# Delta rule's inverse built whole from quarter products in each level, without the transposition, with the two directions half a level apart

### What is the reference?

```python
def gated_delta_chunked(q, k, v, beta, g):
    ...
    a_kk = jnp.where(strict, jnp.einsum("bhnid,bhnjd->bhnij", k_beta, k) * decay, 0.0)
    eye = jnp.eye(c, dtype=q.dtype)
    t_inv = lax.linalg.triangular_solve(eye + a_kk, jnp.broadcast_to(eye, a_kk.shape),
                                        left_side=True, lower=True, unit_diagonal=True)
    u = jnp.einsum("bhnij,bhnjd->bhnid", t_inv, v * beta[..., None])
    w = jnp.einsum("bhnij,bhnjd->bhnid", t_inv, k_beta * jnp.exp(gcum)[..., None])
...
def bidir_gated_deltanet(q, k, v, beta, g):
    fwd = gated_delta_chunked(q, k, v, beta[:, :, 0], g[:, :, 0])
    ...
    return fwd + bwd
```

### Which lines change?

A level now gets both matrices by products: Q = 1 - E'TT (VectorE subtracts from the unit matrix as it empties PSUM), then TT = T'Q (`lu`) and T = Q'T (a new step `lv`, 16 quarter products more), which ScalarE copies to `W[d]`. The four transpositions per level and direction go, `lv` comes in the levels 1 to 4, and `t0` also brings the first T by four products of 64x256 with the unit matrix per direction (`tm`). `side` says in which half of the array a product's result lies, which swaps with the level. In the list direction 1 now runs half a level behind direction 0.

```diff
@@ Plan.delta
             o += [("t0",) + k for k in K]
-            for k in range(1, 6):
-                scan = step == 1 and k < 3
-                o += [("lq", k) + c for c in K]
-                if scan:
-                    o += [("s1", l, 0, k - 1)]
+            o += [("lq", 1) + K[0], ("lq", 1) + K[1], ("lu", 1) + K[0], ("lv", 1) + K[0]]
+            if step:
+                o += [("s2", l, 0, 0)]
+            for k in range(2, 6):
+                o += [("lq", k) + K[0], ("lu", k - 1) + K[1], ("lv", k - 1) + K[1]]
+                if step and k == 3:
+                    o += [("s2", l, 0, 1)]
+                if k == 5:
+                    o += [("dr",) + K[0]]
+                o += [("lu", k) + K[0], ("lq", k) + K[1]]
+                if step and k == 2:
+                    o += [("s1", l, 0, 1)]
                 if k in (3, 4):
                     o += [("kd",) + K[k - 3]]
-                if k == 5:
-                    o += [("dr",) + c for c in K]
-                o += [("lu", k) + c for c in K]
-                if scan:
-                    o += [("s2", l, 0, k - 1)]
-                if step == 1 and k == 3:
+                if k < 5:
+                    o += [("lv", k) + K[0]]
+                if step and k == 3:
                     o += [("zn", l)]
+            o += [("dr",) + K[1], ("lu", 5) + K[1]]
@@ Tensor.delta_inverse
         if what == "t0":
...
+            key = ("tm",) + a
+            ps = self.fill(key, ("T", 1) + K)
+            for a_ in range(2):
+                for c in range(2):
+                    ins = e.matmul(ps[half(a_), span(512 * c, 256)].rearrange("p (r n) -> p r n", r=4), m.mk[half(c), 3, :],
+                                   halves(U)[half(c), a_], start=True, stop=True)
         elif what == "lq":
...
-            ins.then_inc(*self.up("mm_delta", ("full",) + key))
-            key = ("tr",) + a
-            ps = self.fill(key, ("T", k) + K)
-            ins = self.turn_pairs(lambda r_: ps[:, span(128 * r_, 128)], TT)
...
+        else:
+            ps = self.fill(key, ("T", k + 1) + K)
+            for r_, c, a_ in QUARTERS:
+                g, n = side(k, c, a_), side(k - 1, c, a_) if k > 1 else c
+                ins = e.matmul(ps[half(side(k + 1, c, a_)), span(512 * g + 64 * r_)], Q[half(g), span(256 * c + 64 * r_)],
+                               T[half(g), span(256 * n + 64 * r_)], start=True, stop=True)
+def side(k, c, a):
+    return a if k % 2 else a ^ c
@@ Scalar.delta
-        elif what == "lq":
-            e.wait_ge(*self.at("full", "lq", *a))
-            e.activation(bands(m.Q[d][:, :]), bands(self.psum("lq", *a))[:, :, 0:256], ACT.Copy).then_inc(*self.up("a_delta", ("q",) + a))
-            self.copy(("tr",) + a, ("T",) + a, m.W[d][:, 0, :], 0, 512)
+            e.wait_ge(*self.at("full", "tm", *a))
...
+        elif what == "lu":
+            e.wait_ge(*self.at("full", "lu", *a))
+            e.activation(halves(m.W[d][:, 1, :]), result(self.psum("lu", *a)), ACT.Copy).then_inc(*self.up("a_delta", ("W",) + a))
+        elif what == "lv":
+            e.wait_ge(*self.at("full", "lv", *a))
+            e.activation(bands(m.W[d][:, 0, :]), bands(self.psum("lv", *a))[:, :, 0:256], ACT.Copy) \
...
@@ Vector.delta
-        elif what == "lu":
-            k, ps = a[0], self.psum("lu", *a)
-            e.wait_ge(*self.at("full", "lu", *a))
-            TT = halves(m.W[d][:, 1, :])
-            e.tensor_tensor(TT, TT, result(ps), ALU.subtract).then_inc(*self.up("d_delta", ("W",) + a))
+        elif what == "lq":
+            e.wait_ge(*self.at("full", "lq", *a))
+            unit = m.mk[:, 3, :].unsqueeze(1).unsqueeze(1).broadcast_to([128, 2, 4, 64])
+            e.tensor_tensor(m.Q[d][:, :].rearrange("p (c r n) -> p c r n", c=2, r=4), unit, result(self.psum("lq", *a)), ALU.subtract) \
+                .then_inc(*self.up("d_delta", ("q",) + a))
```

More of the change, by code:

```diff
@@ L740, in do @@
             self.turned("grid", self.m.ob2, ("obT2",) + a, 0, 4)
-        elif what in ("dd", "de", "kq", "gram", "qkT", "t0", "lq", "lu", "du", "s1", "s2"):
+        elif what in ("dd", "de", "kq", "gram", "qkT", "t0", "lq", "lu", "lv", "du", "s1", "s2"):
             self.delta(what, *a)
@@ L1321, in delta_inverse @@
         if what == "t0":
+            U = self.first_inverse(K)
             e.wait_ge(*self.at("T0", *K))
             ps = self.fill(key, ("TT",) + K)
-            ins = self.blocks_turned(ps, self.first_inverse(K))
+            self.blocks_turned(ps, U).then_inc(*self.up("mm_delta", ("full",) + key))
+            key = ("tm",) + a
[4 more added lines that the diff above has]
+                                   halves(U)[half(c), a_], start=True, stop=True)
         elif what == "lq":
@@ L1329, in delta_inverse @@
             for r_, c, a_ in QUARTERS:
-                r, s = half(c), span(128 * r_ + 64 * a_)
-                ins = e.matmul(ps[half(a_), span(512 * c + 64 * r_)], m.E[d][r, s], TT[r, s], start=True, stop=True)
-            ins.then_inc(*self.up("mm_delta", ("full",) + key))
-            key = ("tr",) + a
-            ps = self.fill(key, ("T", k) + K)
-            ins = self.turn_pairs(lambda r_: ps[:, span(128 * r_, 128)], TT)
-        else:
+                ins = e.matmul(ps[half(side(k, c, a_)), span(512 * c + 64 * r_)], m.E[d][half(c), span(128 * r_ + 64 * a_)],
+                               TT[half(c), span(128 * r_ + 64 * (side(k - 1, c, a_) if k > 1 else a_))], start=True, stop=True)
+        elif what == "lu":
             e.wait_ge(*self.at("q", k, *K))
@@ L1340, in delta_inverse @@
             for r_, c, a_ in QUARTERS:
-                r = half(a_)
-                ins = e.matmul(ps[half(c), span(512 * a_ + 64 * r_)], T[r, span(128 * r_ + 64 * c)], Q[r, span(256 * c + 64 * r_)],
-                               start=True, stop=True)
+                g, n = side(k, c, a_), side(k - 1, c, a_) if k > 1 else c
+                ins = e.matmul(ps[half(c), span(512 * g + 64 * r_)], T[half(g), span(256 * n + 64 * r_)],
+                               Q[half(g), span(256 * c + 64 * r_)], start=True, stop=True)
+        else:
+            ps = self.fill(key, ("T", k + 1) + K)
+            for r_, c, a_ in QUARTERS:
+                g, n = side(k, c, a_), side(k - 1, c, a_) if k > 1 else c
+                ins = e.matmul(ps[half(side(k + 1, c, a_)), span(512 * g + 64 * r_)], Q[half(g), span(256 * c + 64 * r_)],
+                               T[half(g), span(256 * n + 64 * r_)], start=True, stop=True)
         ins.then_inc(*self.up("mm_delta", ("full",) + key))
@@ L1625, in do @@
             self.root(("qk", a[0]))
-        elif what in ("dd", "de", "kq", "qkT", "t0", "lq", "du", "s2"):
+        elif what in ("dd", "de", "kq", "qkT", "t0", "lu", "lv", "du", "s2"):
             self.delta(what, *a)
@@ L1906, in delta @@
             self.copy(("t0",) + a, ("TT",) + a, m.W[d][:, 1, :], 0, 512)
-        elif what == "lq":
-            e.wait_ge(*self.at("full", "lq", *a))
-            e.activation(bands(m.Q[d][:, :]), bands(self.psum("lq", *a))[:, :, 0:256], ACT.Copy).then_inc(*self.up("a_delta", ("q",) + a))
-            self.copy(("tr",) + a, ("T",) + a, m.W[d][:, 0, :], 0, 512)
+            e.wait_ge(*self.at("full", "tm", *a))
+            e.activation(bands(m.W[d][:, 0, :]), bands(self.psum("tm", *a))[:, :, 0:256], ACT.Copy) \
+                .then_inc(*self.up("a_delta", ("T", 1) + a))
+        elif what == "lu":
+            e.wait_ge(*self.at("full", "lu", *a))
[3 more added lines that the diff above has]
+            e.activation(bands(m.W[d][:, 0, :]), bands(self.psum("lv", *a))[:, :, 0:256], ACT.Copy) \
+                .then_inc(*self.up("a_delta", ("T", a[0] + 1) + a[1:]))
         elif what == "s2":
@@ L2115, in do @@
             ins.then_inc(*self.up("d_grid", ("qkn", a[0])))
-        elif what in ("dd", "de", "gram", "M0", "lu", "dr", "du"):
+        elif what in ("dd", "de", "gram", "M0", "lq", "dr", "du"):
             self.delta(what, *a)
@@ L3069, in do @@
             heads = lambda x_: x_.rearrange("p (h n) -> p h n", h=8)
-            e.wait_ge(*(self.at("full", "o", l, 0, 1) if step else self.at("full", "t0", l, 0, d)))
+            e.wait_ge(*(self.at("full", "o", l, 0, 1) if step else self.at("full", "tm", l, 0, d)))
             e.tensor_tensor(heads(m.kd[d][:, :]), heads(m.qkv[:, 1, t, :]),
```

### What does the profiler show before the change?

One profiled execution on the slowest core, in us unless ns is written; L12 is line 12 of the kernel. 1 busy time (PEld: TensorE's weight loads), 2 busy tenths in 40 slices (PEclk: granted clock), 3 DMA queues, 4 the chain that ended last, 5 costly groups with the idle time before them and its releaser, 6 DMA issues.

```text
span 2645.5 us, 66516 instructions
## 1 busy us (share of the span) xinstructions
PE 2556.8 (97%) x30782; PEld 2085.4 (79%) x30782; DVE 1269.3 (48%) x1710; ACT 942.9 (36%) x1227; POOL 173.9 (7%) x178
## 2 busy tenths in 40 slices
PE   8999999999999999999999999998999999989999
PEld 7977799897786767767667765687779978877997
DVE  6677655556861000010100101388467857846785
ACT  4455443355540000000000000266545645654663
POOL 1000000000000000000000000202500000160000
PEclk9999999999999999999999999999999999999999
DMA  6445855554459999999999999743035445313443
GB/s 218 142 160 174 307 179 182 152 191 161 149 180 394 407 396 404 412 405 409 398 404 410 405 398 418 287 155 117 31 120 185 171 166 194 105 51 121 171 173 104
DMA packets 94362, 635.37 MB, mean 240 GB/s; under 512 B 11328, under 2 KB 12256, under 8 KB 24320
## 3 DMA queue, kind: packets, MB, share of 16 engines
q1 hardware_dynamic: 85392, 598.61, 59.0%
q0 software_dynamic: 7120, 29.70, 4.0%
q10 hardware_dynamic: 1568, 2.75, 0.3%
HBM read 626.17 MB, written 13.24 MB: 242 GB/s over the span
## 4 chain that ended last, share of the span: by engine, by line
PE 79%; DVE 11%; ACT 5%; issue 3%; DMA 3%; SPq 0%; DVEq 0%; ACTq 0%
PE ps L1032 31%; PE ps L756 13%; PE ps L758 13%; PE ps L757 13%; DVE wlo L1946 3%; DMA raw<-in_units_dram 3%; ACT whi L1481 2%; PE ps L1331 1%; ACT s L1829 1%; PE ps L1310 1%; PE ps L1342 1%; DVE s L2306 0%; DVE mx L2268 0%; DVE x L2381 0%; PE ps L964 0%
## 5 line engine op out<-in xcount | busy, mean ns | idle before, releaser
L1946 DVE TENSOR_TENSOR wlo<-raw,whi 128x2048 fp32r<-128x2048 f32 (+5 forms) x250 | 531.6, 2135 | 306.5 <-ACT whi L1481 306.0
L1032 PE MATMUL ps<-raw,xe 128*32 128x256 f32 x10752 | 585.3, 379 | 5.5 <-DMA raw<-in_units_dram 4.7
L1032 PEld LDWEIGHTS ps<-raw,xe 128*32 128x32 f32 x10752 | 391.1, 110 | 194.5 <-DMA raw<-in_units_dram 7.0
L1481 ACT ACTIVATE whi<-raw 128x2048 fp32r<-128x2048 f32 (+4 forms) x252 | 447.8, 1780 | 203.7 <-PE ps L758 188.8
L756 PE MATMUL ps<-xTh,whi 128*128 128x256 f32 x1480 | 418.1, 283 | 0.0
L758 PE MATMUL ps<-xTh,wlo 128*128 128x256 f32 x1480 | 417.4, 282 | 0.0
L757 PE MATMUL ps<-xTl,whi 128*128 128x256 f32 x1480 | 417.3, 282 | 0.0
L2489 DVE TENSOR_TENSOR hb<-ps,hb 128x384 f32<-128x384 f32 x56 | 31.2, 558 | 777.5 <-ACT hb L1656 777.5
L1032 PE MATMUL ps<-raw,hTe 128*32 128x256 f32 x5376 | 291.8, 379 | 3.5 <-issue 3.5
L756 PEld LDWEIGHTS ps<-xTh,whi 128*128 128x128 f32 x1480 | 279.1, 189 | 0.8 <-issue 0.7
L757 PEld LDWEIGHTS ps<-xTl,whi 128*128 128x128 f32 x1480 | 278.8, 188 | 0.1
(11 more groups left out here) (582 smaller groups left out, 3229.7 us busy)
## 6 DMA issues: line engine op xcount, KB each, us to landing
raw<-in_units_dram SPq DMA_DIRECT2D x544, 1024.0 KB, 7.7
raw<-in_units_dram SPq DMA_DIRECT2D x18, 512.0 KB, 3.5
raw<-in_units_dram SPq DMA_DIRECT2D x6, 768.0 KB, 6.9
raw<-in_units_dram SPq DMA_DIRECT2D x8, 544.0 KB, 3.6
raw<-in_units_dram SPq DMA_DIRECT2D x6, 688.0 KB, 4.0
g<-in_b_gate_dram POOLq DMA_DIRECT2D x16, 256.0 KB, 9.2
raw<-in_units_dram SPq DMA_DIRECT2D x4, 576.0 KB, 4.5
rows_y<-yb ACTq DMA_DIRECT2D x7, 288.0 KB, 6.4
```

Source lines behind the costliest of these rows:

```text
L1032: ins = self.e.matmul(bands(ps[r:r + 32, 256 * i:256 * i + 256]), G.x[:, kk, o:o + 32], w[:, k, :, c:c + 128], start=(kk == 0 and i != 1), ...
L1481: self.e.activation(self.m.hi[u % NHL][:, 0:n], self.m.raw[u % NRAW][:, 0:n], ACT.Copy) \
L1946: self.e.tensor_tensor(self.m.lo[u % NHL][:, 0:n], self.m.raw[u % NRAW][:, 0:n], self.m.hi[u % NHL][:, 0:n].bitcast(F32), ALU.subtract) \
```

### What were the times without the change?

| what | us |
|---|---|
| median of three runs (lowest, highest) | 2648.67 (2645.07, 2649.01) |
| span of the profiled execution | 2645.5 |
| TensorE busy in it | 2556.8 |
| the chain that ended last: TensorE's share | 79% |
| first inverse's levels, step 0 of the first layer | 1854.2 to 1874.1 |
| step 1 of that layer, from its first transposition to the use of the inverse | 1884.6 to 1913.0 |
| the same in the second layer | 2325.4 to 2345.2, 2355.8 to 2384.0 |

### Faster or slower?

Run time went up by 1.0%.

The change makes the kernel slower: 2674.22 us median of four runs (2672.41 to 2675.95), the kernel before beside it 2647.86 (2645.07 to 2649.01), a ratio of 1.0100 with a 95% interval of 1.0088 to 1.0111. The median is 26.4 us up. The profiled execution took 2675.95 us, its span is 2674.1, 28.6 over the span of before.

A forecast was written before the change was run, and what follows sets the result against it. TensorE, busy 2556.8 of 2645.5 us, was taken as bound by code at 254 instructions per 3.7 us; 5.0 + 1.0 + 6.3 = 12.3 us a layer, 24.6 in two, gives a median of 2673, range 2661 to 2685.

The forecast's parts named there:

- Code's pace: TensorE's code: no faster than about 254 instructions in 3.7 us; the change adds 464 per inverse, 1.8 pages; chance 0.81.
- the waits are not code's: Rival: long waits come from mixing whole and quarter products and go with it; not slower, 2644 us; chance 0.07.
- deeper store: Rival: a deeper store of code pays for step 0's burst, only step 1 is longer; 12.6 us, 2661; chance 0.08.
- A group's time and the waits' length: Inside the levels: 0.63 us per group of 16 quarter products, with "issue" waits of about 1.2 us every 127 loads.
- Step 0: First inverses' levels in each layer: 1792 instructions, 7.06 pages, 24.9 us against 19.9, so +5.0.
- the credit of 1.2 for the page that lies ready: Start of step 0's levels: the page already there runs at TensorE's own 2.5 us instead of 3.7, so -1.2.
- no such wait over 0.3 us: Sign in the profile after: no wait for VectorE or ScalarE longer than 0.3 us inside the levels.
- `t0`: Start of step 0's inverse: the added wide products cost +1.0 us, between 0 and 2.1.
- Step 1: Second inverses in each layer: 2339 instructions, 9.2 pages, 34.7 us against 28.4, so +6.3.
- GpSimd's masks: 0: In the levels: masks of 1.28 us each start at the end of lq, have nearly a level, and cost 0.
- The clock: Sign: stays 1.00 in the levels. Rival: falls to 1.2 GHz, four groups up to 5.0 us, 2713; chance 0.04.
- The moved subtraction and copies: VectorE's subtraction moved from lu to lq (0.69 us), ScalarE copying TT instead of Q (0.60): cost nothing.

The follow-up runs named there:

- the order alone: Kernel before, keeping its transpositions, subtraction and instructions, but with the directions half a level apart as in the change: 2658.61 us, ratio 1.0040.
- the change in the order of before: Changed kernel's products with the directions side by side again (lq of both, lu of both, lv of both): 2673.91 us, ratio 1.0098.

### Why the prediction held, and where it did not

- **Code's pace**, the theory itself: right. Waits every 127 loads, 3.75 us a page against 3.7 taken, 251 packets as forecast; taking code away and doubling it moved the time by 3.1 and 3.7 us a page. Of the rivals, "the waits are not code's" (2644) falls with the doubled `lv`. The "deeper store" (2661) falls with step 0, which waits as step 1 does. What sets the 3.7 us was not tried. The Trainium skill (Runtime: NRT & Kernel Launch, section "Instruction fetch mechanics") says that the next page is fetched while the current one runs. The trace agrees: TensorE goes on at 1860.42, a packet comes in the slice that begins at 1861.2, and the wait for it ends at 1863.94. The same section of the Trainium skill gives TensorE a store of 2048 instructions, which would have covered the burst. Here it did not: TensorE waits for code at 1860.42, some 508 instructions behind the first `lq`, and then at every page.
- **A group's time and the waits' length**: mis-sized. I took 0.63 us a group from the earlier trace rows, where a transposition follows the group, and waits of 1.2; groups that follow each other need 0.47, as two in the earlier trace rows already show (1895.11 to 1895.57), and the waits are 1.4 to 2.05. The sum does not change, as a page takes 3.7 either way.
- **Step 0**, 24.9 forecast, 26.0 and 25.8 measured: the step that failed is the credit of 1.2 for the page that lies ready. 254 loads, two pages, last from 1853.22 to 1860.42, 3.6 us each, as TensorE stands 0.47 for VectorE and 0.39 for ScalarE in level 1. The wait of 0.95 at the end was foreseen as open (0.9) and counted at 0. That is right for this step 0, where it lies within a page of 3.72 us (1875.45 to 1879.17). Behind the same wait in the second layer's step 0 (0.92, before 2363.10) and in the first layer's step 1 (0.94, before 1925.08) no page wait comes that could take it in, so there it counts. The forecast of no such wait over 0.3 us was wrong.
- **`t0`**, +1.0 forecast. In the first layer nothing came of it: 3.03 us (1850.34 to 1853.37) as before (1851.21 to 1854.24), but in this execution the clock was granted at 1.00 there, where it had been at 0.51. In the second layer both kernels ran it at a low clock, 0.61 before and 0.58 now, and it went from 3.23 us (2320.81 to 2324.04) to 4.30 (2333.77 to 2338.07), +1.1. So the size was right at a like clock, and the first layer's nothing is luck with the clock.
- **Step 1**, 34.7 forecast, 35.1 and 36.9 measured from `t0` to `du`: the step that failed is "GpSimd's masks: 0", which was read from step 0 alone. Direction 1's mask of one level stands behind a GpSimd queue that the scan holds up, and TensorE waits 1.83 and 2.05 us for it. The queue was held up in the kernel before too, but there the mask ended at 1904.38 and TensorE, at 1904.45, had waited only 0.38. In the first layer the page pace hides most of it (1911.61 to 1919.32, two pages of 3.86, against 3.65 with GpSimd's work moved); in the second it does not. Undone, the change stands at 2671.11, 24.2 over the kernel before beside it, near the 24.6 that I put down.
- **The clock**: "1.00 there" was wrong, it fell to 0.50 at 1914.3 and from 2398.9 on, and the rival's price was wrong as well. Just before, TensorE had stood twice in a row, 1.53 and 1.83 us, and 1.28 and 2.05. At 0.50, which is 1.2 GHz, groups begin 0.85 us apart (2400.62, 2401.47), four take 3.4 and not 5.0, still less than a page: 2403.83 to 2407.64, the one page that lies wholly at that clock, took 3.81. So the clock there costs next to nothing. Behind the levels it does: the 63 loads of `du` at 1925.88 took 2.85 us at 0.50, and 1.94 at 1.00 in step 0. Why it did not fall under the page waits of step 0 was not tried and stays open.
- **The moved subtraction and copies**: right inside the levels, where no wait of levels 2 to 4 of step 0 is put down to VectorE or ScalarE. "Nothing" was wrong behind them. ScalarE now copies level 5's result too, and its next work, the rounding of weights, starts at 1880.06, 0.62 us behind the first load of the unit (1879.44); before it started at 1873.03, 1.13 ahead of it. GpSimd's `zs` and masks come later by as much, and TensorE waits 1.26 us for VectorE ahead of step 1's `t0`, where it waited 0.17: the +0.8 and +0.9 us between the steps. This chain is read from the traces; no run was made for it. But the order alone, which keeps VectorE's subtraction, waits 0.17 there, and the change in the order of before waits 1.25.
- **The sum**: 24.6 forecast, 28.6 between the profiled spans, 26.4 between the medians. The span was to be 2670.1 and is 2674.1; the terms that were too small, step 1's masks and the stretch between the steps above all, make up the 4. The median came within 1.2 us because 3.2 had been added for the median's distance from the profiled span, and now it is 0.1. That closeness is luck.

### What carries over to other kernels?

Count instructions, not only busy time: here a long stream of small products runs at the pace of its code, 254 instructions per 3.75 us, and swapping a transposition of 8 instructions for 64 small products lost although the products take no longer. In these traces a wait of a microsecond or more that is marked "issue" and returns at equal counts of instructions is such a page; one off the count was another engine's, and its releaser is found by looking for an engine that ends something just before. Where a stretch was bound by code, over two thirds of added slow products went unseen, and so did most of an order that opens waits of a microsecond, until the code is cut.

### What did the runs show of the hardware?

The clock at 1.2 GHz cost nothing to speak of where code set the pace (3.81 us for one page against 3.75). VectorE transposed 128x512 in blocks in 0.71 us, about the time of a plain pass over the same tile, 0.69. Beside GpSimd's `zs` a VectorE pass over the same size took 2.84 us instead of 0.68 (in the order alone with GpSimd's work moved, and without).
